# Sample attention of a hybrid decoder step: 24 of 128 page gathers issued in the pooling stage, mixes one round later

## The diff under test

GpSimd loads the page table and computes the row numbers at the head of the pooling stage, and issues there the keys and values of sequence 0 and the keys of sequence 1 (24 gathers). Their buffers, in a class of their own, live from the pooling stage to the end of the sample attention. The sample attention's GpSimd begins with the values of sequence 1. TensorE's round b is now: scores of b+1, mix of b-1, fold of b-2, turn of b. ScalarE takes the logits of b+1 between the softening and the weighing of b, and VectorE masks b+1 before it takes the outputs of b-1 and b-2. The buffers, their number and what each gather waits for stay as they were, but for the 24 that are issued early.

```diff
@@ stage_pool, def _(sp) / def _(pool)
+                pages.load_table(sp)
                 sp.wait_ge(cleared, 1)
...
                 pool.iota(icnt[:], pattern=[[0, 2], [1, TP]], base=1, channel_multiplier=0,
                           allow_small_or_imprecise_dtypes=True).then_inc(counted, 1)
+                pages.find_rows(pool)
+                pages.keys(pool, 0)
+                pages.values(pool, 0)
+                pages.keys(pool, 1)
...
+class Pages:
+    def __init__(self, s, m, a):
+        self.rows = s.sb("rows", [P, NSEQ * PAGES], U32)
+        self.kp = [s.sb(f"kp{i}", [P, PAGES, D_B]) for i in range(2)]
+        self.vp = [s.sb("vp0", [P, PAGES, D_B])]
...
+    def load_table(self, sp):
+        sp.dma_start(self.pt_i[:], self.a["page_table"].rearrange("b g -> (b g)").unsqueeze(0).broadcast_to([P, NSEQ * PAGES])).then_inc(self.table_in, 16)
+
+    def find_rows(self, pool):
+        link = chained(pool, self.looked)
+        pool.wait_ge(self.table_in, 16)
+        link(pool.tensor_copy(self.pt_f[:], self.pt_i[:]))
+        link(pool.tensor_scalar(self.pt_f[:], self.pt_f[:], float(PAGE), self.m.rowid[:, 0:1], ALU.mult, ALU.add))
+        link(pool.tensor_copy(self.rows[:], self.pt_f[:]))
+
+    def keys(self, pool, b):
+        table = self.a["cache_kT"].rearrange("g p c k -> (g p) (c k)")
+        for j in range(PAGES):
+            pool.indirect_dma_start(self.kp[b % 2][:, j, :], None, table,
+                                    bass.IndirectOffsetOnAxis(ap=self.rows[:, b * PAGES + j:b * PAGES + j + 1], axis=0)).then_inc(self.kin[b % 2][j], 16)
...
     def fetch_keys(self, pool, b):
         if b >= 2:
             pool.wait_ge(self.scored, 3 * (b - 2) + 2)
+        self.pages.keys(pool, b)
 
     def fetch_values(self, pool, b):
         if b >= 2:
             pool.wait_ge(self.mixed, b - 1)
+        self.pages.values(pool, b)
...
@@ stage_attend_sample
             def _(pool):
-                t.find_rows(pool)
-                for b in range(NSEQ):
+                t.fetch_values(pool, 1)
+                for b in range(2, NSEQ):
                     t.fetch_keys(pool, b)
                     t.fetch_values(pool, b)
 
@@ def _(pe)
                     if b + 1 < NSEQ:
                         t.score(pe, b + 1)
                     if b:
-                        t.fold(pe, b - 1)
+                        t.mix(pe, b - 1)
+                    if b >= 2:
+                        t.fold(pe, b - 2)
                     t.turn(pe, b)
-                    t.mix(pe, b)
+                t.mix(pe, NSEQ - 1)
+                t.fold(pe, NSEQ - 2)
                 t.fold(pe, NSEQ - 1)
 
             def _(act):
+                t.logits(act, 0)
                 for b in range(NSEQ):
-                    t.logits(act, b)
                     t.soften(act, b)
+                    if b + 1 < NSEQ:
+                        t.logits(act, b + 1)
                     t.weigh(act, b)
                     t.keep_weights(act, b)
 
             def _(dve):
                 t.operands(dve)
+                t.mask(dve, 0)
                 for b in range(NSEQ):
-                    t.mask(dve, b)
                     t.stick(dve, b)
+                    if b + 1 < NSEQ:
+                        t.mask(dve, b + 1)
                     if b:
                         t.own_heads(dve, b - 1)
-                        t.outputs(dve, b - 1)
+                    if b >= 2:
+                        t.outputs(dve, b - 2)
                 t.own_heads(dve, NSEQ - 1)
+                t.outputs(dve, NSEQ - 2)
                 t.outputs(dve, NSEQ - 1)
```

More of the change, by code:

```diff
@@ L571, in _, with stage_pool @@
                 ada.scale(dve, 1, 96)
-def stage_pool(nc, m, a):
+def stage_pool(nc, m, a, pages):
     pr = m.proj
@@ L845, in _, with values @@
                 ada.scales(dve)
+class Pages:
+    def __init__(self, s, m, a):
+        self.m, self.a = m, a
+        self.pt_i = s.sb("pt_i", [P, NSEQ * PAGES], I32)
+        self.pt_f = s.sb("pt_f", [P, NSEQ * PAGES])
+        self.rows = s.sb("rows", [P, NSEQ * PAGES], U32)
+        self.kp = [s.sb(f"kp{i}", [P, PAGES, D_B]) for i in range(2)]
+        self.vp = [s.sb("vp0", [P, PAGES, D_B])]
+        self.table_in = s.sem("page_table_loaded")
+        self.looked = Count(s.sem("rows_step"))
+        self.kin = [m.paged[0:PAGES], m.paged[PAGES:2 * PAGES]]
+        self.vin = [m.paged[2 * PAGES:3 * PAGES], m.paged[3 * PAGES:4 * PAGES]]
+    def load_table(self, sp):
[11 more added lines that the diff above has]
+                                    bass.IndirectOffsetOnAxis(ap=self.rows[:, b * PAGES + j:b * PAGES + j + 1], axis=0)).then_inc(self.kin[b % 2][j], 16)
+    def values(self, pool, b):
+        table = self.a["cache_sb_v"].rearrange("n g p h d -> (n g p) (h d)")
+        for j in range(PAGES):
+            pool.indirect_dma_start(self.vp[b % 2][:, j, :], None, table,
+                                    bass.IndirectOffsetOnAxis(ap=self.rows[:, b * PAGES + j:b * PAGES + j + 1], axis=0)).then_inc(self.vin[b % 2][j], 16)
 class AttendSample:
@@ L855, with __init__ @@
     VW = 4 * HD
-    def __init__(self, s, m, a):
-        self.m, self.a, self.CH = m, a, D_B // P
+    def __init__(self, s, m, a, pages):
+        self.m, self.a, self.CH, self.pages = m, a, D_B // P, pages
         R = self.ROWS
-        self.pt_i = s.sb("pt_i", [P, NSEQ * PAGES], I32)
-        self.pt_f = s.sb("pt_f", [P, NSEQ * PAGES])
-        self.rows = s.sb("rows", [P, NSEQ * PAGES], U32)
         self.bias = s.sb("bias", [R, 1])
         self.far = s.sb("far", [R, NSEQ, TS])
-        self.kp = [s.sb(f"kp{i}", [P, PAGES, D_B]) for i in range(2)]
-        self.vp = [s.sb(f"vp{i}", [P, PAGES, D_B]) for i in range(2)]
+        pages.vp.append(s.sb("vp1", [P, PAGES, D_B]))
+        self.kp, self.vp = pages.kp, pages.vp
         self.vnew = s.sb("vnew", [P, D_B])
@@ L880, in __init__ @@
         self.loaded = s.sem("loaded")
-        self.looked = Count(s.sem("rows_step"))
-        self.kin = [m.paged[0:PAGES], m.paged[PAGES:2 * PAGES]]
-        self.vin = [m.paged[2 * PAGES:3 * PAGES], m.paged[3 * PAGES:4 * PAGES]]
+        self.kin, self.vin = pages.kin, pages.vin
         self.cleared = s.sem("cleared")
@@ L903, in loads @@
         a = self.a
-        sp.dma_start(self.pt_i[:], a["page_table"].rearrange("b g -> (b g)").unsqueeze(0).broadcast_to([P, NSEQ * PAGES])).then_inc(self.loaded, 16)
         sp.dma_start(self.bias[:], a["sb_bias"].rearrange("n (h o) -> (n h) o", o=1).unsqueeze(1).broadcast_to([HB, SQ, 1])).then_inc(self.loaded, 16)
@@ L907, in loads @@
         sp.dma_start(self.vnew[0:TS, :], a["v_sample"].rearrange("n b t h d -> (n b t) (h d)")).then_inc(self.loaded, 16)
[L909 to L914, removed]
     def fetch_keys(self, pool, b):
-        table = self.a["cache_kT"].rearrange("g p c k -> (g p) (c k)")
         if b >= 2:
             pool.wait_ge(self.scored, 3 * (b - 2) + 2)
-        for j in range(PAGES):
-            pool.indirect_dma_start(self.kp[b % 2][:, j, :], None, table,
-                                    bass.IndirectOffsetOnAxis(ap=self.rows[:, b * PAGES + j:b * PAGES + j + 1], axis=0)).then_inc(self.kin[b % 2][j], 16)
+        self.pages.keys(pool, b)
     def fetch_values(self, pool, b):
-        table = self.a["cache_sb_v"].rearrange("n g p h d -> (n g p) (h d)")
         if b >= 2:
             pool.wait_ge(self.mixed, b - 1)
-        for j in range(PAGES):
-            pool.indirect_dma_start(self.vp[b % 2][:, j, :], None, table,
-                                    bass.IndirectOffsetOnAxis(ap=self.rows[:, b * PAGES + j:b * PAGES + j + 1], axis=0)).then_inc(self.vin[b % 2][j], 16)
+        self.pages.values(pool, b)
     def score(self, pe, b):
@@ L995, in logits @@
         if b == 0:
-            act.wait_ge(self.loaded, 48)
+            act.wait_ge(self.loaded, 32)
         if b >= 2:
@@ L1082, in outputs, with stage_attend_sample @@
                         self.psf[:, 0:6 * SQ].rearrange("p (u g j) -> p g u j", u=2, j=SQ)).then_inc(self.done, 1)
-def stage_attend_sample(nc, m, a):
+def stage_attend_sample(nc, m, a, pages):
     with Stage(nc, m, "atts") as s:
-        t = AttendSample(s, m, a)
+        t = AttendSample(s, m, a, pages)
         with nc.Block() as block:
@@ L2381, in build @@
     m.yT = sb("y_ab", [P, KC, T])
-    stage_pool(nc, m, a)
-    stage_attend_prompt(nc, m, a)
-    stage_attend_sample(nc, m, a)
+    with Stage(nc, m, "pages", high=True) as s:
+        pages = Pages(s, m, a)
+        stage_pool(nc, m, a, pages)
+        stage_attend_prompt(nc, m, a)
+        stage_attend_sample(nc, m, a, pages)
     held.give("proj_ab", "far_p", "far_s", "headmask", "gsel", "cT", "csel")
```

## What the kernel has to compute

```
def pool_mixer(a, buf, start_pos, pool_w, pool_scale):
    ...                       # trailing means over windows 2, 4, 8, 16
    y = jnp.einsum('btgc,gcd->btgd', diff, pool_w).reshape(bsz, t, D_A) * pool_scale
    return y, raw[:, -POOL_BUF:]

def stick_breaking(q, k, v, q_pos, k_pos, bias):
    ...
    z = einsum('bqhd,bkhd->bhqk', qblk, k) * scale + bias_f
    valid = k_pos[None, :] < pblk[:, None]
    log_keep = where(valid, log_sigmoid(-z), 0.0)
    after = cumsum(log_keep, axis=3, reverse=True) - log_keep
    wts = where(valid, exp(log_sigmoid(z) + after), 0.0)
    return einsum('bhqk,bkhd->bqhd', wts, v)
```

## Where the time went without the edit

| | |
|---|---|
| time, median of 3 runs | 2882.57 us (2881.76 to 2886.76) |
| span of the profiled execution | 2886.1 us; of the runs, 2886.76 us is the one nearest to it |
| mean granted TensorE clock | 0.919 |
| PE busy | 2491.1 us (86%) |
| DVE / ACT / POOL busy | 1517.5 (53%) / 732.3 (25%) / 437.6 us (15%) |
| pooling stage | about 154 to 177.5 us of the span |
| prompt attention | about 178 to 301.5 us |
| sample attention | about 302 to 502 us; PE busy 114.1, POOL 134.9; granted clock 0.69 |

### Its profile

How to read it: one execution, slowest core, us unless ns; L and a number is a source line. 1 busy time by engine, 2 the same in 40 slices (tenths; PEclk the granted TensorE clock), 3 DMA queues, 4 the chain that set the end, 5 groups by cost and what they waited for, 6 DMA issues and landing times. The chain is left out here.

```text
span 2886.1 us, 35447 instructions
## 1 busy us (share of the span) xinstructions
PE 2491.1 (86%) x13616; PEld 2092.3 (72%) x13616; DVE 1517.5 (53%) x3449; ACT 732.3 (25%) x1801; POOL 437.6 (15%) x534
## 2 busy tenths in 40 slices
PE   6957466799999869999989987788999997699997
PEld 4634223579999758999967663365799996699996
DVE  1043222277885697555313563534788757945552
ACT  2134244123332272111021121102233315611111
POOL 1000575001112201212001120000011121021110
PEclk9976677899999999999989987799999999999998
DMA  7655686237889916999623204313488896199992
GB/s 284 234 194 187 212 286 212 109 148 289 340 338 398 426 45 281 426 426 426 261 94 119 90 1 160 146 59 147 163 323 345 352 425 259 70 425 425 424 423 100
DMA packets 103528, 726.86 MB, mean 252 GB/s; under 512 B 13298, under 2 KB 15929, under 8 KB 25409
## 3 DMA queue, kind: packets, MB, share of 16 engines
q1 hardware_dynamic: 56257, 405.82, 35.6%
q0 software_dynamic: 47104, 318.79, 28.1%
HBM read 711.43 MB, written 13.18 MB: 251 GB/s over the span
## 5 line engine op out<-in xcount | busy, mean ns | idle before, releaser
L2109 PE MATMUL exp_ps<-hT,exp_w 128*128 128x192 f32 x4096 | 677.6, 329 | 30.0 <-ACT expin_big L2163 17.1
L2109 PEld LDWEIGHTS exp_ps<-hT,exp_w 128*128 128x128 f32 x4096 | 672.3, 192 | 35.2 <-DMA exp_w<-in_peer_ud_dram 14.4
L2145 PE MATMUL exp_ps<-expin_big,exp_w 128*128 128x192 f32 x4096 | 670.0, 326 | 0.9 <-DMA exp_w<-in_peer_vd_dram 0.6
L2145 PEld LDWEIGHTS exp_ps<-expin_big,exp_w 128*128 128x128 f32 x4096 | 665.1, 190 | 6.1 <-DMA exp_w<-in_peer_vd_dram 5.0
L1998 POOL DMA_INDIRECT expin_uv<-in_peer_uv_dram,expin_expert x256 | 254.8, 995 | 1736.8 <-DVE expin_otok L2018 1315.6
L2004 DVE CUSTOM_DVE_ANT_0 expin_uv<-expin_uv,expin_htok 128x1024 f32<-128x1024 f32 x256 | 313.1, 1224 | 387.2 <-DMA expin_uv<-in_peer_uv_dram,expin_expert 385.9
L2018 DVE SCALAR_TENSOR_TENSOR expin_otok<-expin_uv,expin_ws,expin_otok 128x1024 f32<-128x1024 f32 x256 | 327.7, 1280 | 9.6 <-ACT expin_ws L2013 9.4
L2009 ACT ACTIVATE expin_acts<-expin_dots 128x1 f32<-128x1 f32 x256 | 51.4, 201 | 732.6 <-DVE expin_dots L2004 732.6
L2132 PE MATMUL exp_psw<-hT 128*128 128x128 f32 x768 | 117.9, 304 | 75.5 <-DVE hT L2219 42.6
L356 PE MATMUL ssd_in_ps<-hT,ssd_in_w 128*128 128x320 f32 x640 | 174.2, 436 | 0.0
L356 PE MATMUL peer_q_ps<-hT,expin_big 128*128 128x320 f32 x512 | 146.4, 445 | 26.9 <-DMA expin_big<-in_peer_wq_pk_dram 26.9
(11 more groups left out here) (375 smaller groups left out, 2555.7 us busy)
## 6 DMA issues: line engine op xcount, KB each, us to landing
exp_w<-in_peer_ud_dram SPq DMA_DIRECT2D x128, 1024.0 KB, 7.7
exp_w<-in_peer_vd_dram SPq DMA_DIRECT2D x128, 1024.0 KB, 9.7
norm_w<-in_ada_pk_dram SPq DMA_DIRECT2D x12, 2048.0 KB, 8.4
attp_w<-in_ada_pk_dram SPq DMA_DIRECT2D x12, 2048.0 KB, 8.3
ssd_in_w<-in_ssd_w_in_pk_dram SPq DMA_DIRECT2D x20, 1024.0 KB, 4.8
expin_big<-in_peer_wq_pk_dram SPq DMA_DIRECT2D x16, 1024.0 KB, 4.9
ab_in_w<-in_ab_w_in_pk_dram SPq DMA_DIRECT2D x10, 1024.0 KB, 10.3
state_h<-in_state_ssmT_dram SPq DMA_DIRECT2D x8, 1024.0 KB, 4.8
```

Source lines behind the costliest of these rows:

```text
L2109: ins = pe.matmul(ps[j % 6][:, 0:TD], wt[n % STREAM][:, u * D + c * P:u * D + (c + 1) * P], m.hT[:, c, 0:TD], start=(c == 0), stop=(c == K ...
L2145: ins = pe.matmul(acc[c // 2][:, (c % 2) * TD:(c % 2 + 1) * TD], wt[n % STREAM][:, u * D + c * P:u * D + (c + 1) * P], chunk[:, j, :], sta ...
```

## Measured

Run time went up by 0.95%.

| | kernel before | changed kernel |
|---|---|---|
| time, median | 2884.48 us (4 runs, 2881.76 to 2886.76) | 2912.66 us (4 runs, 2910.18 to 2916.83) |
| ratio to before | 1 | 1.0095, 95% interval 1.0079 to 1.0112 |
| profiled execution: time, span | 2886.1 us span | 2910.18 us, 2908.4 us span |
| ahead of the pooling stage | 154.1 us | 157.9 us |
| pooling stage | 23.7 us | 39.3 us |

The account below looks back on a forecast made before the run. The prediction took the sample attention to run at the pace of GpSimd's gathers, one every 1.25 us. It summed 2882.6 + 12 (pooling stage) + 41 (sample attention) = 2935 us, range 2914 to 2950.

Parts of the forecast that it names:

- the price of the sample attention: Sample attention: first mix some 38 us in, five rounds, then the last two sequences; 241 us in place of 200, +41.
- Sample attention paced by gathers: Sample attention before the change: GpSimd starts a gather every 1.25 us; TensorE waits for keys, never for values.
- The gate: Sample attention: values of b wait for the mix of b-2, now behind scores needing all keys of b; the larger added term.
- The pooling stage, forecast +12 us: Pooling stage: table lands near 157, rows about 1.3 us, 24 gathers 30 to 33; stage ends near 189, +12 us.
- The stretch to the first value gather behind a mix: Head of the sample attention: the first mix ends some 38 us into the stage.
- the five rounds: Sample attention after the first mix: five rounds of about 35 us follow, 177 us.
- the rest: End of the sample attention: the last two sequences' softening, turn, mix and fold, about 26 us.
- Within a round: Sample attention round: gathers 20 us, slow ones 1.5, landing about 5, scores 4, mix 4.1 to 6.9; about 35 against 21.5.
- The saving of the early gathers: Sample attention: 24 gathers, 30 us of issuing, and the first key wait removed; some 38 us back without a late mix.
- The way to the other side: Sample attention: if value gathers met no late mix, some 38 us return against 12 added, about 2857 us; faster 0.05.

## Looking back

### Why the prediction was right in its mechanism and wrong in its size

The main cause of the slowdown is TensorE's order in the sample attention: the mix of b-2 now stands behind the scores of b. The value gathers of b overwrite the values of b-2 and so wait for that mix; the scores ahead of it wait for the last keys of b. GpSimd, which issues all gathers in one order, stands still from its last key gather until keys have landed, scores are made and the mix is done, 10 to 12 us in each of six rounds, 63.4 us in all, and rounds grow from 21.8 to 31.7 us on average (a round is one sequence's share, from its first value gather to the next one's). With the mix alone put back ahead of the scores, the sample attention fell from 216.2 to 176.0 us and the kernel from 2912.66 to 2874.94 us, faster than before (ratio 0.9971, interval 0.9957 to 0.9986). With the new order and without the early gathers, the kernel took 2934.68 us against 2884.07. The rest of the new order weighs nothing that these runs can tell: with the early gathers, the kernel took 2874.94 us with only the mix put back and 2873.03 us with all engines in their old order.

The prediction was 2935 us (2914 to 2950), slower with a chance of 0.93; the time was 2912.66 us, slower, and 1.3 us below the range. The step that failed is the price of the sample attention, 25 us too high; the pooling stage, priced nearly 4 us too low, hid a part of that. Point by point:

- Sample attention paced by gathers, at 1.25 us each, before the change: right. GpSimd had no wait for TensorE there.
- The gate (values wait for a mix that now stands behind the scores): right, shown by the two runs just named, one with the mix alone put back and one with the new order alone.
- The pooling stage, forecast +12 us: it took 39.3 us in place of 23.7, +15.7 before rounding. The start and the issuing came as reckoned, but the stage was taken to end with the last issue. It ended 4.8 us later: the last issue was done at 192.5 us, the DMA engines still worked until about 195.4, and the next stage began at 197.3.
- The sample attention, forecast at 241 us, +41: this is the term that was mis-sized. It took 216.2 us, +16.0. The stretch to the first value gather behind a mix took 34.3 us (forecast 38), the five rounds 158.6 us (177), and the rest 23.4 us (26).
- Within a round, 35.4 us in the forecast's sum and 31.7 measured on average, two steps failed. One was the clock. The forecast took the last half of the scores with the new keys at 4 us and the mix at up to 6.9, from rows in which most of this ran at a granted clock of 0.5 (1.2 GHz). In four of the five rounds the same work ran at 1 (2.4 GHz), in 1.9 us and 4.4 with the signal to GpSimd; over all five, the two took 6.8 us, and the sum had 8.9 left for them. The other was arithmetic: it counted the last gather's full interval of 1.25 us and then the whole time from its issue to its landing. From the first value gather to the start of the last half of the scores it had 26.5 us, and 24.9 were measured.

The clock can be read from the windows over the last half of the scores (each line has the stretch, its length, the busy time and count of PE, PEld, DVE, ACT and POOL, the granted clock, the share of the DMA engines and GB/s); first the kernel before (scores of 386.8 to 391.7), then the changed kernel (the last half of the scores, the mix and the fold):

```profile
386.80:391.70 4.90, 4.85 (x28) 2.17 (x29) 0.00 (x0) 0.00 (x0) 3.68 (x5) 0.50 0.98 326
```

```profile
372.80:379.20 6.40, 6.35 (x82) 3.80 (x83) 0.22 (x1) 3.28 (x4) 0.04 (x1) 1.00 0.01 3
```

Both windows are full of work, so the difference lies in what came before. In the kernel before, TensorE waited 5.3 us for keys, ran the first half of the scores in 3.6 us at 0.50, and waited 2.9 us again. In the changed kernel it waited 17.5 us, ran the first half in 3.3 us, and waited 1.6 us. The three lines are its wait, the first half and the short wait behind it, by whose start the clock had risen:

```profile
350.50:367.90 17.40, 0.01 (x1) 0.04 (x3) 4.99 (x3) 5.13 (x7) 13.56 (x13) 0.50 0.86 281
367.90:371.30 3.40, 3.33 (x12) 0.62 (x12) 0.00 (x0) 0.00 (x0) 0.94 (x1) 0.57 0.96 311
371.30:372.80 1.50, 0.00 (x0) 0.00 (x0) 0.00 (x0) 0.68 (x1) 0.00 (x0) 1.00 0.27 111
```

The Trainium skill, "TensorE: Matmul & The Clock Gate", section "What's actually happening", says that TensorE's default is the throttled clock and that activity releases it; this trace agrees, with 0.50 while TensorE stood still and 1.00 behind the first half of the scores. It is not so in every round: at 403.7 us the last half of the scores followed a first half of 3.6 us and a wait of only 1.2 us, and it still ran at 0.50, in 3.6 us. Over that round's work at 404.0 to 412.3 us the granted clock was 0.74, and the round was 33.1 us long against 30.9 to 32.1 for the others. So these rows show at which clock the work ran, and not a way to tell it beforehand.

- The saving of the early gathers was priced well only in direction. Alone, they shortened the sample attention by 26.4 us and lengthened the pooling stage by 15.7, and the kernel took 2873.03 us against 2884.07 (ratio 0.9970, interval 0.9953 to 0.9986). Of the 38 us that the issuing and the first wait for keys were to give back, 9.2 us returned as a wait of GpSimd for the first mix.
- The way to the other side that was named, value gathers that meet no late mix, was put at about 2857 us. With the mix ahead of the scores the kernel did turn faster, but took 2874.94 us: 8.9 us went to the same first wait and nearly 4 to the longer pooling stage, and the rest of the 18 us is not traced.
- Nothing was forecast for the prompt attention, whose code is unchanged; it measured 115.5 us in place of 124.2. Over the five profiled kernels without gathers in it, it varied from 115.5 to 124.2 us, whether the pooling stage ahead of it was long or short, with granted clocks of 0.75 to 0.68. So part of the 22.3 us between the two profiled spans is most likely spread, and the two terms of the change, +15.7 and +16.0, sum to 31.6 us before rounding against 28.2 between the medians.

With the gathers moved on into the prompt attention, the pooling stage fell back to 23.5 us, but their transfers met the loads of that stage's weights, and the first part of it took 6 us longer (38.5 us in place of 32.4). The kernel took 2903.56 us, ratio to before 1.0080 (1.0051 to 1.0109), which overlaps the changed kernel's ratio of 1.0095 (1.0079 to 1.0112); whether the move helps is left open by these runs.

### What to carry to other kernels

When an instruction is moved behind another one, look for who is waiting for it to give a buffer back, and follow that waiter's queue: a queue that issues in order hands one late release on to everything behind it, here the next sequence's keys. Take the durations of compute from rows at the clock that the new pattern of work will get, and keep both levels in the range when that is not known. Where issuing is moved into an earlier stage, compare it with the free time of the issuing engine there, with the landing of the last transfer counted in.

### What the runs showed of the hardware beyond that

A stage in which GpSimd had issued gathers did not end with the last issue but 4.8 us later. This held in all three kernels that issue 24 gathers in the pooling stage: 192.5 to 197.3, 190.9 to 195.7 and 188.2 to 193.0 us. The transfers had ended about 1.9 us before that in each of the three. Without gathers in it, the same stage ended 0.4 us behind ScalarE's last instruction (177.4 to 177.8). Whether it is the landing itself that the stage's end waits for was not tried apart.

A gather takes 0.95 us of GpSimd, but the one that begins beside VectorE's scan took 2.08 or 2.09, in all seven rounds of the changed kernel. Beside VectorE's other two instructions of the same size, SCALAR_TENSOR_TENSOR and TENSOR_TENSOR, it is held too. From the timeline of the kernel with the mix ahead of the scores:

```profile
362.99 1.29 DVE L1089 SCALAR_TENSOR_TENSOR atts_e<-atts_z,atts_e 96x1088 f32<-96x1088 f32 x1 [8.14 <-ACT atts_e L1039]
363.42 1.68 POOL L881 DMA_INDIRECT pages_kp<-in_cache_kT_dram,pages_rows  x1 [0.30 <-issue]
...
364.31 2.42 DVE L1093 TENSOR_TENSOR_SCAN atts_suffix<-atts_e,atts_none 96x1088 f32<-96x1088 f32 x1
365.40 2.08 POOL L881 DMA_INDIRECT pages_kp<-in_cache_kT_dram,pages_rows  x1 [0.31 <-issue]
```

Both gathers end about 0.8 us after the VectorE instruction in which they began: 365.10 against 364.28, and 367.48 against 366.73. In the changed kernel 21 gathers of the sample attention began within one of the three instructions, and each ended 0.75 to 0.83 us after that instruction's end. So a gather is lengthened by what is left of the instruction, up to 1.1 us in this kernel, and not by a fixed amount.

The Trainium skill, "GPSIMD Engine Reference", section "8. Key points", says that GpSimd shares its SBUF interfaces with VectorE and contends with VectorE instructions that have two SBUF inputs. The rows agree, as each of the three instructions reads two tensors in SBUF.
